# A decoder kernel: the next block's rows loaded in quarters, scaled and turned by the vector engine

**Profile.** One profiled execution on the slowest core, in us unless ns is written; L12 is line 12 of the kernel. 1 busy time (PEld: TensorE's weight loads), 2 busy tenths in 40 slices (PEclk: granted clock), 3 DMA queues, 4 the chain that ended last, 5 costly groups with the idle time before them and its releaser, 6 DMA issues.

```text
span 3563.1 us, 80754 instructions
## 1 busy us (share of the span) xinstructions
PE 3445.3 (97%) x33272; PEld 2619.7 (74%) x33272; DVE 1923.1 (54%) x4974; ACT 1338.2 (38%) x3669; POOL 242.9 (7%) x340
## 2 busy tenths in 40 slices
PE   7999999999999999999999999999999999999998
PEld 5768686877868778686567786868777687776864
DVE  3646465555646546465346465656546464463653
ACT  2333334243343433524423333342433435335343
POOL 3200000000000000000041000000000000000000
PEclk9999999999999999999999999999999999999999
DMA  6654353525435153252355534435163351632511
GB/s 205 208 176 157 140 188 117 187 85 186 136 112 203 51 203 124 102 180 68 114 183 191 189 133 172 156 124 196 58 228 118 115 179 48 237 104 90 191 55 67
DMA packets 268960, 514.56 MB, mean 144 GB/s; under 512 B 28965, under 2 KB 199923, under 8 KB 256051
## 3 DMA queue, kind: packets, MB, share of 16 engines
q1 hardware_dynamic: 247059, 463.72, 38.0%
q0 software_dynamic: 11648, 41.95, 3.3%
q10 hardware_dynamic: 9888, 3.74, 0.4%
HBM read 472.89 MB, written 47.49 MB: 146 GB/s over the span
## 4 chain that ended last, share of the span: by engine, by line
PE 81%; DVE 7%; ACT 6%; issue 3%; DVEq 2%; ACTq 1%; SPq 0%; DMA 0%; POOL 0%; POOLq 0%
PE bank L799 74%; PE bank L803 7%; DVEq L1535 2%; ACT hT L2336 1%; ACT Q L2512 1%; ACTq L2488 1%; ACT L2489 1%; ACT PT L2628 0%; ACT qr L2511 0%; ACT Sm L2585 0%; DVE mix L1595 0%; DVE T L1677 0%; DVE T L1679 0%; DVE pr L1675 0%; DVE mix L1747 0%
## 5 line engine op out<-in xcount | busy, mean ns | idle before, releaser
L799 PE MATMUL bank<-hT,win 128*128 128x256 f32 (+3 forms) x6384 | 1191.8, 340 | 4.6 <-ACT hT L2336 4.5
L799 PEld LDWEIGHTS bank<-hT,win 128*128 128x128 f32 (+1 forms) x6384 | 955.2, 187 | 145.3 <-issue 37.6
L799 PE MATMUL bank<-wout,win 128*128 128x128 f32 x3136 | 379.9, 276 | 0.0
L799 PEld LDWEIGHTS bank<-wout,win 128*128 128x128 f32 x3136 | 364.7, 192 | 1.0
L799 PE MATMUL bank<-kv,Q 96*128 96x512 f32 (+3 forms) x640 | 276.5, 530 | 0.2
L1885 DVE TENSOR_REDUCE ml<-bank 128x1 f32<-128x512 f32 (+3 forms) x320 | 195.5, 611 | 143.5 <-PE bank L799 133.0
L803 PEld LDWEIGHTS bank<-cst,Sm 128*128 128x128 f32 x1344 | 157.6, 140 | 145.0 <-issue 69.2
L803 PE MATMUL bank<-cst,Sm 128*128 128x128 f32 x1344 | 210.6, 278 | 24.8 <-ACT Sm L2585 17.9
L799 PE MATMUL bank<-wout,mix 128*128 128x512 f32 x480 | 220.7, 607 | 10.9 <-ACT hT L2336 8.8
L2585 ACT ACTIVATE Sm<-bank,ml 128x512 f32<-128x512 f32 (+3 forms) x320 | 199.6, 624 | 74.5 <-DVE ml L1890 68.6
L799 PEld LDWEIGHTS bank<-wout,mix 128*128 128x128 f32 x480 | 89.5, 193 | 121.5 <-issue 115.4
(11 more groups left out here) (519 smaller groups left out, 5919.8 us busy)
## 6 DMA issues: line engine op xcount, KB each, us to landing
win<-wfast SPq DMA_DIRECT2D x98, 1024.0 KB, 6.4
win<-in_w_in SPq DMA_DIRECT2D x78, 1024.0 KB, 5.2
win<-wfast SPq DMA_DIRECT2D x98, 768.0 KB, 4.5
wout<-in_w_out SPq DMA_DIRECT2D x60, 512.0 KB, 7.3
out_xres<-xin SPq DMA_DIRECT2D x16, 1024.0 KB
xin<-in_x_prompt SPq DMA_DIRECT2D x15, 1024.0 KB
xin<-out_xres SPq DMA_DIRECT2D x15, 1024.0 KB
win<-in_w_in SPq DMA_DIRECT2D x16, 896.0 KB, 4.8
```

The source lines that it names most:

```text
L799: return pe.matmul(out, lhsT, rhs, start=start, stop=stop, skip_group_check=True)
```

**Starting point.**

- time, median of 3 runs: 3565.73 us (3564.42 to 3566.42)
- the profiled execution: 3564.9 us, span 3563.1 us
- TensorE matmuls busy: 3445.3 us, 97% of the span
- TensorE weight loads busy: 2619.7 us, 74%
- VectorE busy: 1923.1 us, 54%
- ScalarE busy: 1338.2 us, 38%
- GpSimd busy: 242.9 us, 7%
- granted TensorE clock: 0.994 of full speed
- data moved: 514.56 MB, mean 144 GB/s

**Task.**

```
def rms_norm(x, g):
    y = x * lax.rsqrt(jnp.mean(x * x, axis=-1, keepdims=True) + RMS_EPS)
    return y * g
def trunk_layer(x, ...):                       # D_MODEL 1024, groups of 256 columns
    h = rms_norm(x, p['pre_g'])
    proj = jnp.einsum('bsd,de->bse', h, p['w_in'])
    ...                                        # convolution, RWKV-7, latent attention, memory attention
    mixed = jnp.concatenate([conv_out * silu(c_gate), rwkv_out * silu(r_gate),
                             mla_out * silu(mla_gate), mem_out * silu(mem_gate)], axis=-1)
    x = x + rms_norm(jnp.einsum('bse,ed->bsd', mixed, p['w_out']), p['post_g'])
```

**Modification.** The next block's rows are loaded by four transfers: quarter g (256 features) of all 256 tokens goes to partitions 32g to 32g+31, 8 groups of 32 tokens side by side. ScalarE sums the squares of each group's quarter rows (8 instructions instead of 2), a product with a 0/1 matrix on TensorE adds the four quarters, ScalarE copies the 8 columns and GpSimd takes the roots. The vector engine scales each group by root and gain and turns it in 32x32 blocks straight into `hT`, all of it between the second gate and the product of gate and memory output. TensorE's two turns and ScalarE's scalings and copies go, for every block but the first two sets of rows of a layer. Feature 8p+k now lies on partition p, slice k, so `w_in` is loaded in that order. The projection out waits for `mix` at slice 6 instead of at its start. `bonus` is computed between the sixth and the seventh pair of `rwkv_prepare`, ahead of where it was.

```diff
-        s_x = sig("x_loaded", 16)
+        s_x = sig("x_loaded", 64)
...
-                    sp.dma_start(xin[:, :, :], prompt_rows(l, tok)).then_inc(s_x.h, 16)
+                    rows = xres[l, tok:tok + T, :] if l else a["x_prompt"][0, tok:tok + T, :]
+                    for g in range(4):
+                        sp.dma_start(xq[32 * g:32 * g + 32, :, :], rows[:, 256 * g:256 * g + 256].rearrange("(t j) c -> j t c", j=32)).then_inc(s_x.h, 16)
...
-                    src = a["w_in"][sl, :, c0:c0 + w].rearrange("a (k p) n -> p (a k) n", p=P)
+                    src = a["w_in"][sl, :, c0:c0 + w].rearrange("a (p k) n -> p (a k) n", k=KD)
...
     (TensorE, attention)
                     scores(c)
+                if B.turns:
+                    pe.wait_ge(s_ss.h, s_ss.at(B.px + 1, 1))
+                    mm(PP[4][:, 0:8], K("rep"), xsum[:, 0:8]).then_inc(s_xt.h, 2)
                 tile(B, 24)
...
             def project_out(B):
                 w = min(B.n, P)
-                if B.turns:
-                    turn_x(B.px + 1, 0, bank=0)
                 if B.last:
                     prompt_states(B.l)
-                pe.wait_ge(s_mix.h, s_mix.at(B.ot, 1))
-                if B.prompt:
-                    pe.wait_ge(s_uvr.h, s_uvr.at(B.ip, 1))
+                    pe.wait_ge(s_mix.h, s_mix.at(B.ot, 1))
+                pe.wait_ge(s_uvr.h, s_uvr.at(B.ip, 1))
                 for i0, k in enumerate(OUT_ORDER):
-                    if B.turns and i0 == 3:
-                        turn_x(B.px + 1, 1, bank=2)
+                    if k == 6:
+                        pe.wait_ge(s_mix.h, s_mix.at(B.ot, 1))
...
             def sample_step(B, i0):
-                if i0 == 1 and B.turns:
-                    pe.wait_ge(s_hT.h, s_hT.at(B.px + 1, 1))
...
     (VectorE)
+            def scale_rows(B, k):
+                if k == 0:
+                    v.wait_ge(s_xr.h, s_xr.at(B.px + 1, 2))
+                v.scalar_tensor_tensor(xq[:, k, :], xq[:, k, :], xsum[:, 8 + k:9 + k], gain[:, :], MULT, MULT)
+
+            def turn_rows(B):
+                v.wait_ge(s_pj.h, s_pj.at(B.ip, NTILES))
+                for k in range(8):
+                    last = v.transpose(hT[:, :, 32 * k:32 * k + 32], xq[:, k, :].rearrange("p (i k) -> p k i", k=KD))
+                last.then_inc(s_hT.h, 2)
+                drain()
+                v.tensor_copy(st[:, 47:48], st[:, 46:47]).then_inc(s_xn.h, 2)
...
             rwkv_prepare:
                     take_pair(B, 5, cxs)
+                bonus(B)
+                if B.fast:
                     take_pair(B, 6, u[:, :, 2:2 + T])
...
             rwkv_chunks:
-                bonus(B)
                 for j in range(2):
                     v.wait_ge(s_gr.h, s_gr.at(ip, j + 1))
...
                     gate(B, 2, Bp)
+                    if B.turns:
+                        for k in range(8):
+                            scale_rows(B, k)
                     drain()
+                    if B.turns:
+                        turn_rows(B)
                     memory_out(B)
                     rwkv_finish(B)
...
     (ScalarE)
+                def sum_quarters(px):
+                    act.wait_ge(s_x.h, s_x.at(px, 64))
+                    for t in range(8):
+                        if t == 4:
+                            act.drain()
+                        last = act.activation(flat3(OO)[:, (t % 4) * 256:(t % 4 + 1) * 256], xq[:, t, :], ACT.Square, accum_out=xsum[:, t:t + 1])
+                    last.then_inc(s_ss.h, 1)
+                def take_sums(px):
+                    act.wait_ge(s_xt.h, s_xt.at(px, 2))
+                    act.activation(xsum[:, 8:16], PP[4][:, 0:8], ACT.Copy).then_inc(s_ss.h, 1)
...
                     if B.turns:
-                        sum_squares(B.px + 1)
+                        sum_quarters(B.px + 1)
...
-                    if B.turns:
-                        act.wait_ge(s_sur.h, s_sur.at(ip, 2))
-                        normalise(B.px + 1, 0)
...
-                    if B.turns:
-                        take_h(B.px + 1, 0, tile_cols(0), bank=0)
-                        normalise(B.px + 1, 1)
-                        take_h(B.px + 1, 1, tile_cols(1), bank=2)
...
     (GpSimd)
+            def row_roots(px):
+                pool.wait_ge(s_ss.h, s_ss.at(px, 2))
+                pool.tensor_scalar(xsum[:, 8:16], xsum[:, 8:16], 1.0 / D, EPS, MULT, ADD)
+                pool.drain()
+                pool.tensor_tensor(xsum[:, 8:16], xsum[:, 8:16], mhalf[:, :].broadcast_to([P, 8]), POW).then_inc(s_xr.h, 2)
```

More of the change, by code:

```diff
@@ L62 @@
 NPAIR = len(PAIRS)
-VECS = [("pre", 8), ("conv", 6), ("mu", 7), ("w0", 2), ("a0", 2), ("kk", 2), ("ka", 2), ("rk", 2),
+VECS = [("conv", 6), ("mu", 7), ("w0", 2), ("a0", 2), ("kk", 2), ("ka", 2), ("rk", 2),
         ("lg", 2), ("lb", 2), ("qn", 2), ("kn", 1), ("mn", 8)]
@@ L111, in constants @@
     put("scan", np.broadcast_to((np.arange(T) % C != 0)[None, :] * 1.0, (P, T)))
-    put("rep", (r == q % 32) * 1.0)
+    put("rep", (r % 32 == q % 32) * 1.0)
     put("tmask", (r // 32 == np.arange(4)[None, :]) * 1.0)
@@ L205, in build_program @@
         xin = sb("xin", [P, 2, D])
-        st = sb("st", [P, 48])
+        st = sb("st", [P, 48]); xsum = sb("xsum", [P, 16])
+        gain = sb("gain", [P, 256]); preT = sb("preT", [P, KD])
         T12 = sb("T12", [P, 4, T]); T1, T2 = T12[:, 0:2, :], T12[:, 2:4, :]
@@ L278, in build_program @@
         memT = kv[:, 8192:10240].rearrange("p (k n) -> p k n", k=KD)
+        xq = xin[:, :, :].rearrange("p j d -> p (j d)").rearrange("p (t c) -> p t c", c=256)
         winf = win[:, :, :].rearrange("p s n -> p (s n)")
@@ L335, in build_program @@
         s_const = sig("const_loaded", 0)
-        s_lvl = sig("layer_vectors_loaded", 16 * len(VECS))
+        s_lvl = sig("layer_vectors_loaded", 16 * (len(VECS) + 5))
         s_lw = sig("layer_weights_loaded", 16 * 9)
@@ L559, in memory_loads @@
                 sp.wait_ge(s_vr.h, s_vr.at(l, 0))
-                rows("pre", a["pre_norm_g"][sl, :])
+                sp.dma_start(preT[:, :], a["pre_norm_g"][sl, :].rearrange("a (p k) -> p (a k)", k=KD)).then_inc(s_lvl.h, 16)
+                for g in range(4):
+                    sp.dma_start(gain[32 * g:32 * g + 32, :], a["pre_norm_g"][sl, 256 * g:256 * g + 256].broadcast_to([32, 256])).then_inc(s_lvl.h, 16)
                 rows("conv", a["conv_w"][sl].rearrange("a k c -> a (k c)"))
@@ L597, in load_x @@
                     if px == l * IT + 2:
-                        sp.sem_inc(s_x.h, 16)
-                    sp.dma_start(xin[:, :, :], prompt_rows(l, tok)).then_inc(s_x.h, 16)
+                        sp.sem_inc(s_x.h, 64)
+                    rows = xres[l, tok:tok + T, :] if l else a["x_prompt"][0, tok:tok + T, :]
+                    for g in range(4):
+                        sp.dma_start(xq[32 * g:32 * g + 32, :, :], rows[:, 256 * g:256 * g + 256].rearrange("(t j) c -> j t c", j=32)).then_inc(s_x.h, 16)
                 sp.wait_ge(s_xn.h, s_xn.at(l * IT, 0))
@@ L604, in _ @@
                     sp.dma_start(xin[0:NS, 0, :], sample_rows(l)).then_inc(s_x.h, 16)
+                    sp.sem_inc(s_x.h, 48)
                 else:
-                    sp.sem_inc(s_x.h, 16)
+                    sp.sem_inc(s_x.h, 64)
                 for p in (0, RD, NOPE):
@@ L653, in repack @@
                     c = GROUPS[TILES[PAIRS[i]][0]][1]
-                    rows = a["w_in"][l, :, c:c + P].rearrange("(k p) n -> p k n", p=P)
+                    rows = a["w_in"][l, :, c:c + P].rearrange("(p k) n -> p k n", k=KD)
                     sp.dma_start(wfast[l, i, :, 0:2 * 512].rearrange("p (k n) -> p k n", n=P), rows).then_inc(s_wst[0].h, 16)
-                    rows = a["w_in"][l, D // 2:D, c + P:c + 2 * P].rearrange("(k p) n -> p k n", p=P)
+                    rows = a["w_in"][l, :, c + P:c + 2 * P].rearrange("(p k) n -> p k n", k=KD)[:, KD // 2:KD, :]
                     sp.dma_start(wfast[l, i, :, 3 * 512:4 * 512].rearrange("p (k n) -> p k n", n=P), rows).then_inc(s_wst[1].h, 16)
@@ L824, in turn_x @@
                 for dt in range(KD):
-                    last = tr(PP[bank + dt // 4][:, (dt % 4) * P:(dt % 4 + 1) * P], xn[:, dt * P:(dt + 1) * P], P)
+                    last = tr(PP[bank + dt // 4][:, (dt % 4) * P:(dt % 4 + 1) * P], xn.rearrange("p (c k) -> p k c", k=KD)[:, dt, :], P)
                 last.then_inc(s_xt.h, k)
@@ L1364, in sample_step @@
                         pe.wait_ge(s_sdv.h, s_sdv.at(l, SDV["variance"]))
-                        pe.wait_ge(s_hT.h, s_hT.at(B.px + 1, 2))
                         for i in range(7):
@@ L1572, in seen_tiles @@
                 v.wait_ge(s_pa.h, s_pa.at(B.ip, k))
+            def scale_rows(B, k):
[9 more added lines that the diff above has]
+                v.tensor_copy(st[:, 47:48], st[:, 46:47]).then_inc(s_xn.h, 2)
             def token_sums(B):
                 h = [[hT[:, a * 4:(a + 1) * 4, j * P:(j + 1) * P] for j in range(2)] for a in range(2)]
```

(17 more changed lines are left out.)

**After the run.** Slower: a run takes 0.86% more time than it did.

| | before | after |
|---|---|---|
| median of 6 runs each | 3565.07 us (3560.49 to 3568.89) | 3593.92 us (3591.91 to 3599.79) |
| profiled execution's span | 3563.1 us | 3592.5 us |
| granted clock, mean of the span | 0.994 | 0.987 |

The ratio is 1.0086, 95% interval 1.0074 to 1.0097: the change made the kernel 28.9 us slower. It was forecast at 3559.5 us.

The account below looks back on a forecast made before the run. The prediction took the kernel as bound by TensorE (97% busy) and summed -17.4 (six blocks), +15 (eight blocks), -5 (bonus) and +1.5 (small product) to about -6 us: 3559.5 us, between 3541 and 3583.

Parts of the forecast that it names:

- 2.9 us less for TensorE in each of 14 projections, and blocks 4 to 6 keep it: End of 14 blocks: turns and waits leaving TensorE save 2.9 us each; six blocks keep it, -17.4 us.
- The 0.88 us wait: Before the output projection: TensorE's wait for ScalarE's scaled rows goes, 0.88 us of the 2.9 us.
- The sixteen instructions take 6.1 us, a turn as long as a product: Between second gate and memory product: sixteen 128x256 vector instructions take 5.7 us, some 6.1 us with drains.
- Blocks 0 to 3 lose 1.6 to 2.7 us each, 15 us: Decode steps in these projections get vector results later: block 2 loses 1.6 us, block 0 nearer 2.7; 8 blocks, +15.
- an idle time of 4.8 us: Block 2's projection: TensorE idles 4.8 us before its product, which moves from 616.15 to about 618.6.
- that an idle time costs its own length: Block 2's projection: 4.8 us of idling, less the second turn, counted as a 1.6 us loss, nothing added for the clock.
- The bonus gives 5 us, for the vector engine keeps its later times: Bonus moved ahead of the sixth pair: removes most of a 7.3 us wait, counted as 5 us.
- +1.5 us (the small product for the sums): TensorE's small product for the sums of squares adds 0.1 us a block, 1.5 us.
- The strongest way to end slower: A 128x256 turn takes twice a product's time, 0.72 us: 8 decode-bound blocks wait 2.9 us more, 23 us; 3582 us.

**Why the prediction was wrong.**

The prediction was 3559.5 us, between 3541 and 3583; the time is 3593.92 us. **The main cause of the slowdown: in blocks 0 to 3 of each layer, decode steps stand inside TensorE's output projection and need vector results, and the change put 7.8 us of vector instructions (eight scalings, eight turns) ahead of them. TensorE waited 54.0 us for them instead of 4.1 us, and after each of these waits it ran some microseconds at 1.2 GHz, 40.1 us in these projections instead of 6.8 us.** With the scalings and turns left out the kernel took 3535.35 us; with the scalings alone moved ahead of the gate, into time in which the vector engine waited anyway, it took 3561.94 us.

Point by point:

- *2.9 us less for TensorE in each of 14 projections, and blocks 4 to 6 keep it.* Right where nothing else came in: blocks 5 and 6 show down to -3.2 us each. But blocks 4 keep only 1.5 us, since a decode step holds them for 1.4 us, and one block 5 waited 1.3 us for output weights. Six blocks gave 13.5 us, not 17.4. The 0.88 us wait among the 2.9 us was taken for one for ScalarE's scaled rows; by its line (L2336) it was for ScalarE's copy of the first turn into `hT`. It went all the same.
- *The sixteen instructions take 6.1 us, a turn as long as a product.* This term was mis-sized. The scalings took 3.25 us for eight, 0.41 us each, and the turns 4.29 us, 0.54 us each, where four products of the same size took 1.43 us, 0.36 each. From the end of the gate to the memory product it was 7.8 us: 1.7 us more in each of 8 blocks, 13.6 us. The Trainium skill, Vector Engine (DVE) Microarchitecture Reference, section 3.8, has the turn pipelined at one element per cycle and lane. This trace doesn't show a turn as fast as a product: a product of 256 elements took 0.42 us alone and one of 512 took 0.69 us, so 256 elements more cost it 0.27 us, but the turns of 256, float32 read at a stride of 8 elements, took 0.54 us each even back to back. No run tells whether type or stride does it.
- *Blocks 0 to 3 lose 1.6 to 2.7 us each, 15 us.* They lost 44.6 us. The mechanism of the delay and its place were right: in block 2 an idle time of 4.8 us was forecast, and 6.04 us came. With the waits filled by spare products these blocks still lost 26.2 us against before, close to 15 + 13.6: this is the delay itself.
- *The step that failed altogether: that an idle time costs its own length.* Behind 6.04 us of idling four products took 3.49 us instead of 1.88 us: the granted clock had fallen to 0.5 during the wait and stayed there for 6.8 us. The prediction charged nothing for it. The remaining 18.4 us of the 44.6 are this: they went when TensorE was given spare products while it waited, and the whole kernel then took 3582.31 us, 11.6 us less. The clock's records give the same size: TensorE was busy at 1.2 GHz for 40.1 us in these projections, and for 3.4 us with the waits filled, and half of the difference is 18.3 us. The kernel before had 6.8 us of it, so against that kernel the clock's part is 16.6 us and the delay's 28.0 us. The Trainium skill, TensorE: Matmul & The Clock Gate, Part 1, says that "the default state is throttled, and activity releases the throttle". The traces agree: 93.3 us at 1.2 GHz with the waits open, 35.6 us with the waits filled.
- *The bonus gives 5 us, for the vector engine keeps its later times.* Too low: moving the bonus alone, on the kernel before, gave 10.7 us. In the changed kernel the stretches it acts in became 7.1 us shorter, where -5 us and +1.5 us (the small product for the sums) had been forecast.
- *Nothing was charged for the start.* The vectors' new loads, four of them copies of the gain to 32 partitions each, stand ahead of the others, TensorE's opening wait went from 13.9 to 14.8 us, and a wait for input weights of 1.9 us came in; block 0's output projection began 3.7 us later. Whether the new loads did this wasn't tried.
- *The strongest way to end slower* was a turn of twice a product's time ahead of the decode steps, at 3582 us. The turn took 1.5 times a product's time, and with the clock and the rest in it that was enough for 3594 us.

The sum as measured: +3.7 (start) + 44.6 (blocks 0 to 3: 26.2 delay, 18.4 clock) - 13.5 (blocks 4 to 6) - 7.1 (stages between) + 1.8 (block 7 and what follows) = +29.5 us, the difference of the two spans (29.4). The split of the 44.6 us comes from one execution each. By the medians of the whole kernels, filling the waits gave 11.6 us; the filled kernel lost some microseconds elsewhere, in the longer projections of block 6 and behind.

**What to carry to other kernels.**

Work that leaves the limiting engine isn't free of it: follow the queue of the engine that takes it, past the result that you moved, to every later result on that queue that the limiting engine waits for, block kind by block kind. Where such an engine already has a gap ahead of the place, put the work into the gap: eight instructions moved from behind the gate to ahead of it gave 32 us back. And price a new idle time of TensorE at more than its length: here the products behind a wait of 6.0 us took almost twice as long, and those behind a wait of 2.9 us, in the same block, did not.

**What the runs showed of the hardware.**

- A turn in 32x32 blocks of 128x256 float32, read at a stride of 8 elements, took 0.60 us alone and 0.54 us each in a run of eight. A scaling of the same size, by one value per partition and by a second tensor, took 0.48 and 0.41 us, a product of two tensors 0.42 and 0.36 us.
- The granted clock fell to 1.2 GHz within each wait of 6.0 to 8.3 us and stayed there for 6.8 to 10.2 us, of which TensorE was busy for 3.1 to 6.5 us. With the scalings moved it fell for 6.8 us within waits of 3.3 to 5.1 us (blocks 0 and 1), and not at 2.9 us (blocks 2 and 3). The length of the wait alone doesn't decide: in block 0 of the kernel before it fell for 3.4 us behind a wait of 2.06 us, in a place where products of 8 columns stand beside it, and in the kernel with the spare products it stayed at 2.4 GHz through a wait of 3.3 us for input weights. Spare products into an unread bank kept it at 2.4 GHz in blocks 1 to 3; in block 0 of layer 0, 3.4 us remained.
- GpSimd's power of 8 columns took 1.68 us (0.54 to 0.58 us for one column); it was hidden here.
